# A two-layer hybrid trunk: which B and C tiles are convolved ahead of the scan, and by which engine

### What is the reference?

```
full = concat([conv0, xbc])                       # 3 rows of history, then the tokens
xbc  = silu(depthwise_causal_conv(full, conv_w, conv_b))
new_conv = full[:, -3:]                           # an output
xs, B, C = split(xbc)                             # 16 tiles of x; 4 groups of B and of C, a tile each
dt = softplus(dt_raw + dt_bias);  a = cumsum(dt * -exp(a_log))
cb = C B^T per chunk;  L = exp(a_i - a_j), causal
y  = (cb * L) (x dt) + C state * exp(a);  state = decay * state + B (x dt decay)
y  = rmsnorm(y * silu(z)) @ w_ssd
```

### What does the change do?

Of the eight tiles of B and C only those of group 0 are convolved ahead of the scan. The other six products are made ahead of it too, but ScalarE only copies them out of PSUM (`evict_late`). GpSimd scales them and lays them beside their history (`late_input`) and applies the four taps (`late_taps`): the first of the six ahead of the scan, between two low parts, the other five in the scan's steps, inputs in even steps and taps in odd ones. ScalarE applies their SiLU in the scan's steps (`late_silu`), and the transposes of B and the `cb` of groups 1 to 3 are made in the steps of the group before. The filler matmuls (`fill`) are gone. `cb` and `bt` hold fewer groups, the order of the weight units is changed, and the convolution's history rows leave in one store at the end of the scan in place of one for each tile.

```diff
+PRE = (0, N_GROUPS, 2 * N_GROUPS) + tuple(c for g in range(1, N_GROUPS) for c in (g, N_GROUPS + g))
+NEARLY = 3
+NLATE = len(PRE) - NEARLY
+LATE_BANK = (0, 1, 0, 1, 2, 0)
...
@@ GpSimd
                 pool.tensor_tensor(so[...], st[...], rep(ds_, HEAD_DIM, 3), ALU.mult).then_inc(st_dec, 1)
+                if e < NLATE:
+                    (late_taps if q else late_input)(L, e)
                 lo(L * UNITS + U0["ssd"] + z_at(t, last) + AHEAD, slot_of("ssd", z_at(q + 2, last) + AHEAD))
+            def late_input(L, e):
+                c = PRE[NEARLY + e]
+                pool.wait_ge(late_out, L * NLATE + e + 1)
...
+                h3 = seqs(xpe[:, 0:CP], CSTRIDE)
+                pool.memset(xpe[:, CP:CP + HIST], 0.0)
+                pool.tensor_copy(h3[:, :, 0:HIST], seqs(cst[:, c, :], HIST))
+                pool.tensor_tensor(h3[:, :, HIST:CSTRIDE], seqs(late[:, e, 0:SAMPLE], STEPS), seqs(rpre[:, 0:SAMPLE], STEPS), ALU.mult)
+                pool.tensor_tensor(xpe[:, CP + HIST:CW], late[:, e, SAMPLE:T], rpre[:, SAMPLE:T], ALU.mult)
+                pool.drain()
+                pool.tensor_copy(seqs(cso[:, c, 0:SEQS * HIST], HIST), h3[:, :, STEPS:CSTRIDE])
+                pool.tensor_copy(cso[:, c, SEQS * HIST:CKEEP], xpe[:, CW - HIST:CW])
+            def late_taps(L, e):
+                c = PRE[NEARLY + e]
+                n = CW - HIST
+                if L + e:
+                    pool.wait_ge(e_done, L * NLATE + e)
+                for k in range(CONV_K):
+                    tap = par[:, L, G_CW + CONV_K * c + k:G_CW + CONV_K * c + k + 1].broadcast_to([P, n])
+                    pool.tensor_tensor((tapped if k else cve)[:, :], xpe[:, k:k + n], tap, ALU.mult)
+                    if k:
+                        pool.drain()
+                        ins = pool.tensor_tensor(cve[:, :], cve[:, :], tapped[:, :], ALU.add)
+                        if k == CONV_K - 1:
+                            ins.then_inc(e_conv, 1)
+                        pool.drain()
-                run(L, U0["dt"] + 2, U0["ssd"] + 1)
+                for u in range(U0["dt"] + 2, U0["ssd"] + 1):
+                    ahead(L, u)
+                    if u == U0["dt"] + 5:
+                        late_input(L, 0)
+                        late_taps(L, 0)
-                        ssd_step(L, TILES_PER_GROUP * g + j, j % 2, False)
+                for t in range(KI):
+                    ssd_step(L, t, t % 2, t == KI - 1, t // 2 + 1)
@@ ScalarE
+            def evict_late(L, e):
+                act.wait_ge(g_full, L * N_G + M0["dt"] + 1 + NEARLY + e + 1)
+                act.activation(late[:, e, :], gb[LATE_BANK[e]][:, 0:T], ACT.Copy).then_inc(late_out, 1)
...
-                for c in range(2 * N_GROUPS):
...
+                ahead(L, "dt", 3)
+                silu_xbc(L, 0, 0, bc[:, 0, :], 1, N_GROUPS)
+                act.activation(ea[:, :], par[:, L, G_AL:G_AL + N_HEADS], ACT.Exp)
+                act.wait_ge(dt_a, L * 2 + 1)
+                act.activation(sp[:, 2, :], sp[:, 1, :], ACT.Exp, scale=-1.0).then_inc(dt_b, 1)
+                evict_late(L, 0)
+                ahead(L, "dt", 4)
+                evict_late(L, 1)
+                silu_xbc(L, N_GROUPS, 1, bc[:, N_GROUPS, :], 2, 2 * N_GROUPS)
+                evict_bt(L, 0, 0)
+                ahead(L, "dt", 5)
...
+                act.wait_ge(cso_done, (L + 1) * NXC)
+                act.wait_ge(e_conv, (L + 1) * NLATE)
+                act.dma_start(conv_out[L * NXBC:(L + 1) * NXBC, :, :].rearrange("c p k -> p c k"), cso[:, :, :]).then_inc(cso_free, 16)
                 act.dma_start(ph, pst_in[L, :, :, :]).then_inc(s_ph, 16)
@@ TensorE, in the scan's step
+                if g_in is not None and j == 1:
+                    b_token_major(L, g_in, 1)
+                if g_in is not None and j == TILES_PER_GROUP - 1:
+                    b_times_c(L, g_in, 1)
...
+                if g_in is not None and j == 1:
+                    pe.wait_ge(bt_free, L * N_GROUPS + g_in + 1)
+                    zero_meta()
+                if g_in is not None and j == TILES_PER_GROUP - 1:
+                    pe.wait_ge(cb_free, L * N_GROUPS + g_in + 1)
+                    zero_meta()
@@ TensorE, ahead of the scan
+                late_unit(0)
+                pe.wait_ge(xbc_done, L * NXC + 2)
+                late_unit(1)
+                b_token_major(L, 0, 0)
+                late_unit(2)
+                pe.wait_ge(dt_a, L * 2 + 1)
+                b_times_c(L, 0, 0)
+                late_unit(3)
                 pe.wait_ge(a4_done, L + 1)
...
                 ins.then_inc(cum_full, 1)
-                fill(10)
-                b_times_c(3)
-                fill(16)
+                late_unit(4)
+                pe.wait_ge(bt_free, L * N_GROUPS + 1)
+                x_token_major(L, 0, 0)
+                late_unit(5)
+                pe.wait_ge(cb_free, L * N_GROUPS + 1)
+                zero_meta()
+                pe.wait_ge(late_out, L * NLATE + NLATE - 1)
+                log_l(L, 0)
                 pe.wait_ge(dec_done, L + 1)
```

More of the change, by code:

```diff
@@ L344, in build @@
         cso_done = sem("conv_rows_staged")
-        cso_free = [sem(f"conv_rows_stored{i}") for i in range(2)]
+        cso_free = sem("conv_rows_stored")
         pso_done = sem("pool_rows_staged")
@@ L364, in _, with unit @@
         def _(sp_):
-            def unit(u, slot):
+            def unit(u, slot, at=None):
                 sp_.wait_ge(w_rawfree, u + 1)
-                sp_.dma_start(wraw[:, slot, :], wts[u, :, :]).then_inc(w_landed[slot], 16)
+                sp_.dma_start(wraw[:, slot, :], wts[u if at is None else at, :, :]).then_inc(w_landed[slot], 16)
             def units(L, u0, u1):
@@ L377, in _ @@
                 sp_.dma_start(cst[:, :, :], cst_in[L, :, :, :]).then_inc(s_hist, 16)
-                units(L, U0["f1o"], UNITS)
+                units(L, U0["f1o"], U0["dt"])
+                for n, c in enumerate((-1,) + PRE):
+                    unit(L * UNITS + U0["dt"] + n, slot_of("dt", n), L * UNITS + U0["bc"] + c)
+                later = U0["ssd"] + 1
+                for u in range(later, -(-later // RING) * RING):
+                    unit(L * UNITS + u, u % RING)
+                units(L, -(-later // RING) * RING, UNITS)
             for s in range(AHEAD):
@@ L575, in exp_l, with group_c_apart @@
                 act.activation(gb[3][0:n0, 0:2 * n0], gb[3][0:n0, 0:2 * n0], ACT.Exp).then_inc(l_exp, 1)
-            def group_c_apart(L, g):
-                act.wait_ge(consts, 2)
-                act.wait_ge(xbc_done, L * NXBC + N_GROUPS + g + 2)
+            def group_c_apart(L, g, first=False):
+                if first:
+                    act.wait_ge(consts, 2)
+                    act.wait_ge(xbc_done, L * NXC + 3)
                 c = bc[:, N_GROUPS + g, 0:SAMPLE].rearrange("p (a r i) -> p a r i", a=SEQS // 2, r=2)
@@ L601, in ssd_step @@
                     exp_l(L, t + 1, 1 - q)
-                    silu_xbc(L, 2 * N_GROUPS + t + 1, xs[:, 1 - q, :], pair, 1 - q, XS_BANK, rows)
+                    if g_in is not None and j == 1:
+                        evict_bt(L, g_in, 1)
+                    if g_in is not None and j == TILES_PER_GROUP - 1:
+                        act.wait_ge(e_done, L * NLATE + 2 * g_in)
+                        evict_cb(L, g_in)
+                    c = 2 * N_GROUPS + t + 1
+                    silu_xbc(L, c, t + 3, xs[:, 1 - q, :], XS_BANK, c + 1 if rows else None)
                 z = z_at(t, last)
@@ L608, in ssd_step @@
                 ahead(L, "ssd", z_at(q, last), 2 * t - 2 * q)
+                if g_in is not None and j % 2 == 0:
+                    act.wait_ge(e_conv, L * NLATE + 2 * g_in - 1 + j // 2)
                 act.wait_ge(g_out, L * N_G + M0["ssd"] + z + 1 + RING)
@@ L611, in ssd_step @@
                 act.activation(zb, zb, ACT.Silu).then_inc(gate_done, 1)
+                if g_in is not None and j == 0:
+                    late_silu(L, g_in, bc[:, 1, :])
+                if g_in is not None and j == 2:
+                    late_silu(L, N_GROUPS + g_in, bc[:, N_GROUPS + g_in, :])
                 if last:
@@ L657, in _ @@
                 act.wait_ge(s_hist, (L + 1) * 16)
+                if L:
+                    act.wait_ge(cso_free, L * 16)
                 history(L, 0)
-                for c in range(2 * N_GROUPS):
[L661 to L682, removed]
@@ new lines, in _ @@
+                ahead(L, "dt", 4)
[3 more added lines that the diff above has]
+                ahead(L, "dt", 5)
+                act.wait_ge(dt_a, L * 2 + 2)
+                act.activation(sp[:, 4, :], sp[:, 3, :], ACT.Ln).then_inc(dt_b, 1)
+                evict_late(L, 2)
+                ahead(L, "dt", 6)
+                group_c_apart(L, 0, True)
+                evict_cb(L, 0)
+                load_states(L, 0)
@@ new lines, in _ @@
+                evict_late(L, 3)
+                ahead(L, "dt", 7)
```

(49 more changed lines are left out.)

156 lines of the change are left out of this document (64 added, 92 removed).

### What did one profiled run look like?

The page is one execution under the profiler, slowest core; times in us unless marked ns, Lnnn a source line. Parts: engine busy times, 40 slices in busy tenths (PEclk is TensorE's granted clock), DMA queues, the critical chain, the costliest instruction groups (busy, mean ns, idle before and its releaser), DMA issues.

```text
span 2008.7 us, 39692 instructions
## 1 busy us (share of the span) xinstructions
PE 1955.9 (97%) x13704; PEld 1908.3 (95%) x13704; DVE 924.9 (46%) x1843; ACT 956.8 (48%) x1586; POOL 1241.2 (62%) x555
## 2 busy tenths in 40 slices
PE   7999999999999999999999999999999999999998
PEld 6999989999899998999989999899998999989997
DVE  4222058888636325221052210678886463353412
ACT  4433357777533444333344333577774334444432
POOL 6667754555566666667766677535555667666675
PEclk9999999999999999999999999999998999999999
DMA  4444433445444343444434444334444444434443
GB/s 177 143 146 152 157 107 119 166 171 171 156 154 147 137 147 112 139 142 153 156 115 138 144 155 156 105 122 163 172 172 154 147 147 139 154 105 148 152 165 115
DMA packets 88219, 292.26 MB, mean 145 GB/s; under 512 B 16848, under 2 KB 17872, under 8 KB 88144
## 3 DMA queue, kind: packets, MB, share of 16 engines
q1 hardware_dynamic: 68544, 249.13, 37.2%
q10 hardware_dynamic: 19600, 42.15, 5.9%
HBM read 269.29 MB, written 21.95 MB: 145 GB/s over the span
## 4 chain that ended last, share of the span: by engine, by line
PE 86%; DVE 6%; ACT 3%; POOL 1%; DVEq 1%; issue 1%; DMA 1%; ACTq 0%; SPq 0%; POOLq 0%
PE gb L1163 25%; PE gb L1167 25%; PE gb L1166 25%; PE kb L1371 2%; POOL wlo L390 1%; DVE alo L807 1%; DVE gb L884 1%; ACT ahi L500 1%; PE kb L1335 1%; PE kb L1327 1%; PE kb L1360 1%; PE kb L1353 1%; DVE x L829 1%; PE kb L1305 1%; PE gb L1293 1%
## 5 line engine op out<-in xcount | busy, mean ns | idle before, releaser
L390 POOL TENSOR_TENSOR wlo<-wraw,whi 128x1024 fp32r<-128x1024 f32 x474 | 1139.8, 2405 | 688.0 <-ACT whi L467 649.7
L1163 PE MATMUL gb<-ahi,whi 128*128 128x336 f32 (+1 forms) x2256 | 719.5, 319 | 13.6 <-ACT bc L562 4.8
L1167 PE MATMUL gb<-ahi,wlo 128*128 128x336 f32 (+1 forms) x2256 | 714.9, 317 | 0.0
L1166 PE MATMUL gb<-alo,whi 128*128 128x336 f32 (+1 forms) x2256 | 714.0, 316 | 0.0
L467 ACT ACTIVATE whi<-wraw 128x1024 fp32r<-128x1024 f32 x469 | 489.4, 1052 | 189.7 <-PE gb L1163 146.1
L1163 PEld LDWEIGHTS gb<-ahi,whi 128*128 128x128 f32 x2256 | 427.0, 189 | 18.8 <-POOL wlo L390 8.3
L1166 PEld LDWEIGHTS gb<-alo,whi 128*128 128x128 f32 x2256 | 427.4, 189 | 0.0
L1167 PEld LDWEIGHTS gb<-ahi,wlo 128*128 128x128 f32 x2256 | 425.8, 189 | 0.0
L1163 PE MATMUL gb<-bhi,whi 128*128 128x336 f32 (+1 forms) x1240 | 391.0, 315 | 1.1 <-DVE blo L1117 0.7
L1167 PE MATMUL gb<-bhi,wlo 128*128 128x336 f32 (+1 forms) x1240 | 388.9, 314 | 0.0
L1166 PE MATMUL gb<-blo,whi 128*128 128x336 f32 (+1 forms) x1240 | 388.9, 314 | 0.0
(11 more groups left out here) (206 smaller groups left out, 2012.4 us busy)
## 6 DMA issues: line engine op xcount, KB each, us to landing
wraw<-wts SPq DMA_DIRECT2D x474, 512.0 KB, 3.2
ssm_o<-tail ACTq DMA_DIRECT2D x32, 576.0 KB, 4.0
st<-ssm_in ACTq DMA_DIRECT2D x32, 512.0 KB, 3.3
x<-x_in ACTq DMA_DIRECT2D x2, 672.0 KB, 5.1
pool_o<-tail ACTq DMA_DIRECT2D x2, 540.0 KB, 4.7
y<-fo ACTq DMA_DIRECT2D x4, 256.0 KB, 2.2
tail<-pst_in ACTq DMA_DIRECT2D x2, 480.0 KB, 4.6
conv_o<-cso ACTq DMA_DIRECT2D x48, 13.5 KB, 2.4
```

Source lines behind the costliest of these rows:

```text
L390: pool.tensor_tensor(wlo[:, s, :], wraw[:, s, :], whi[:, s, :].bitcast(F32), ALU.subtract).then_inc(w_lo, 1)
L1163: ins = pe.matmul(gb[bank][:, 0:n], whi[:, slot, w], xh, start=first and j == 0, stop=False)
L1166: pe.matmul(gb[bank][:, 0:n], whi[:, slot, w], xl, start=False, stop=False)
L1167: ins = pe.matmul(gb[bank][:, 0:n], wlo[:, slot, w], xh, start=False, stop=last and j == tiles - 1)
```

### How long did it take before?

| what | value |
|---|---|
| median of 3 runs | 2012.42 us (2010.6 to 2014.5) |
| the profiled execution | 2010.52 us, span 2008.7 us |
| TensorE (PE) busy | 1955.9 us, 97% |
| GpSimd (POOL) busy | 1241.2 us, 62% |
| ScalarE (ACT) busy | 956.8 us, 48% |
| VectorE (DVE) busy | 924.9 us, 46% |
| chain that ended last | PE 86%, DVE 6%, ACT 3%, POOL 1% |

### Did it help?

The edit cost 1.1% of the run time.

The changed kernel takes 2034.66 us (median of 4 runs, 2033.25 to 2036.22) against 2011.51 us for the kernel before in the same comparison: the ratio is 1.0114, 95% interval 1.0102 to 1.0126, about 23 us slower. The forecast was 2016 us with a range that ended at 2026 us. Its direction was right and its size was not.

A forecast was written before the change was run, and what follows sets the result against it. TensorE was taken to bound the kernel. Per layer, 6.7 us saved less 0.5, 2, 5 and 1 us is 1.8 us lost, 3.6 us in both layers: 2016 us, range 2003 to 2026 us.

The forecast's parts named there:

- the 3.6 us of the forecast: Whole kernel: net loss predicted over both layers, 1.8 us in each, giving 2016 us.
- GpSimd's sizes: GpSimd's added serial work: four multiplies and three adds about 7.4 us a tile, an input about 2.3 us.
- The stop ahead of the scan: Ahead of the scan: first input and taps stand between two low parts, so TensorE stops for about 5 us a layer.
- late high parts: Ahead of the scan: a high part, late behind ScalarE's exponentials, costs TensorE another 1 us a layer.
- the forecast's terms: Ahead of the scan: fills and waits removed, about 6.7 us a layer, against stops of 5 and 1 us.
- the step from a busier GpSimd to a late low part: In the scan: z unit's low part, queued behind taps, comes up to about 1 us late in five steps a layer.
- the term of 2 us: In the scan: cost a layer of the z unit's late low part, taken as 2 from 0 to 5 us.
- the added zeroing matmuls: TensorE's extra zeroing matmuls: perhaps 0.5 us added in a layer.
- The credit for the fillers: TensorE's path in a layer: removed fills of 1.44 and 2.16 us counted as gain, within about 6.7 us.
- The other side: Taps nearer 6 us, earlier high parts, stop ahead of scan 2 us: about 2004 us; chance of faster 0.30.

### Why the direction was right and the size was not

The main cause of the measured 23 us is that the convolution's new place cost TensorE time at three points where it bounds the kernel, each worth 8 to 14 us: VectorE was held by GpSimd's shifted instructions in the scan's steps, a load behind the scan queued up behind a store, and the first tile's taps stood in the way of a low part ahead of the scan. Each was undone alone (13.5, 8.9 and 8.4 us better) and all three together (30.0 us better, 2004.58 us). The third was in the forecast, and the direction came from it; the first two were not, and there its steps failed. Without the two the ratio left is 1.0014, 2.8 us slower, near the 3.6 us of the forecast; this is an estimate from the two kernels that undid them one by one, good to about 5 us.

- **GpSimd's sizes were right.** The forecast had 7.4 us for a tile's taps and 2.3 us for its input, scaled from an add of 336 columns and a multiply of 1024. Measured were 6.7 us from the first tap's start to the last one's end (multiplies of 0.79 us, adds of 0.95 us, 360 columns) and 1.8 us.

- **The stop ahead of the scan was foreseen, and its size too.** The forecast was 5 us for the low part queued behind the taps and 1 us for late high parts, in a layer. TensorE stopped for 3.50 us, and for 2.5 us at two other low parts whose high parts came late: 6.0 us, split otherwise. The sum had no term for the clock: behind the long stop 18 matmuls ran at the lower granted clock (0.50) where 9 had in the kernel before, which adds about 1.1 us. The scan of layer 0 started 3.1 us earlier; the forecast's terms come to 3.2 us (6.7 less 6.0, and 2.5 for the transposes and products that left this stretch). With the taps spread between low parts the kernel got 8.4 us faster, 4.2 us a layer.

- **In the scan the step from a busier GpSimd to a late low part failed.** The forecast said that the z unit's low part would come up to 1 us late behind the taps, 2 us a layer. TensorE waited there on no low part. The low part that the taps pushed back ran into VectorE's running sum of squares instead. That sum has both inputs in SBUF, and it was held until GpSimd's instruction ended: 2.62 us in place of 0.50, and longer than 0.50 us five times in layer 0. Where the excess was more than VectorE's spare time in the step that followed (0.3 to 1.7 us), TensorE waited, four times and 4.4 us in all; behind one of these stops the granted clock also fell, which cost about 1.5 us. From the first step to the last the scan grew by 11.2 us a layer. With a running maximum that reads PSUM in the sum's place and GpSimd unchanged it grew by 5.1 us, and the whole kernel was 11.3 us faster. So the term of 2 us was 6.1 us, by another mechanism. Of the 5.1 us that remain, 2.5 are the transposes and products moved there, as the forecast had it (0.25 and 0.59 us for a group), 1.5 the added zeroing matmuls, for which it had 0.5 (six pairs of 0.24 us), and 0.5 two short waits.

- **The single store behind the scan was not in the sum at all.** It is visible in the diff: one store of 324 KB in runs of 108 bytes, issued on the same queue just ahead of the load of the pooling history. The store took 12.0 us, the load landed 12.6 us after its issue in place of 4.6, VectorE waited 12.4 us, and TensorE waited 2.7 us for the inverse root mean square behind it and ran about 1 us longer at the lower clock after that. The load's issue behind the store also held ScalarE for 4.2 us in place of 0.65, and TensorE waited 1.1 us for a low part whose high part was late for it. With the load issued first the changed kernel was 8.9 us faster; the single store put into the kernel before alone made it 8.4 us slower.

- **The credit for the fillers was right in the sum and wrong as a rule.** The forecast counted 3.6 us of filler matmuls a layer as removed cost. In the kernel before, leaving them out alone made it 2.4 us slower: waits for SiLU and evictions of 3.2 us took their place in layer 0, and behind the waits the granted clock fell from 1.00 to 0.50. It was the change that removed those waits, and only with them did the fillers' time come free.

- **The other side was real but needed edits.** The forecast named 2004 us as the way to a faster kernel, with a smaller stop ahead of the scan and taps near 6 us. The taps took 6.7 us, between that and the 7.4 of the sum. With the three losses undone the kernel takes 2004.58 us, and with two high parts made earlier 2002.10 us, 0.5% under the kernel before. That the first of these is the time named is luck: two of the three losses undone were not in the forecast.

Added up, a layer was forecast to lose 1.8 us and lost 11.6. In the scan the loss was 6.2 us more than its terms (11.2 against 2, 0.5 and 2.5 for the moved work), and the store brought 4.4; that is 12.4 together with the 1.8, within what these terms are good for.

### What carries over to other kernels?

Before work moves to GpSimd, look at what its shifted instructions will overlap: here a VectorE instruction with both inputs in SBUF waited out whole GpSimd instructions (2.62 us in place of 0.50), and it is VectorE's spare time in the step that follows, not GpSimd's busy share, that says what this costs. When many small stores become one, ask what stands behind it on the same queue and who needs that soon; issue the urgent load first. A filler that covers a wait is no cost, and here it also kept TensorE's clock up, so its removal is a gain only together with the wait.

### What did the runs show of the hardware?

- The hold works both ways. Ahead of the scan VectorE's spreading of B (64x1024, both inputs in SBUF, 298.81 to 300.02 us) came first, and GpSimd's low part that started at 299.20 us took 3.06 us in place of 2.38. The low parts that started during the same instruction in the scan took 2.72, 2.77 and 2.56 us. The profile books the held time as busy time of the instruction that waits, so it appears in no list of waits: the only sign is a duration off its usual value (0.50 us for the sum of squares in all 32 cases before, 0.50 to 2.68 us after).
- A store of 324 KB in 24 runs of 108 bytes to a partition took 12.0 us, a load of 480 KB in rows of 3,840 bytes 4.6 us. Issued behind that store on the same queue, the load held the engine that issued it for 4.21 and 5.74 us; ahead of it, for 0.45 us.
- Of four stops of TensorE in the scan of layer 0 (0.8 to 1.3 us each, as pairs of waits) one, 0.83 and 0.43 us at 391 us, was followed by a stretch at the lower granted clock: matmuls every 0.28 us in place of 0.155, from 394.0 to 397.5 us. There the clock cost about as much (1.5 us) as the stop (1.3 us). Another of 1.3 us, at 447 us, was followed by none.
- Fillers kept the clock up. With 26 filler matmuls in TensorE's waits ahead of the scan the granted clock was 1.00 from 326 to 334 us; without them, behind waits of 1.3 and 2.6 us, it was 0.50 from 330 to 334 us.
